# Hybrid S5 and short-convolution decoder step on eight cores: each 128x128 weight block of the transposed-output projections is multiplied in four parts of 32 columns

## The chip, the cores and the metric

One Trainium2 chip; the kernel runs as one program on its 8 cores, and no core sends anything to another. The time is the device time in microseconds (us) of the slowest core, and the number that is compared is the median of the runs. Cores 0 to 3 lie on one die, 4 to 7 on the other.

## What is computed

One layer of a decoder trunk for a new prompt of 512 rows and for 8 sequences of 8 rows each, all in float32. Cut to what matters here:

```python
proj = jnp.einsum('bld,dn->bln', x, w_in)                     # 2048 -> 10240 columns
u_a, z_a, b_c, c_c, h_c, z_c, g_a, g_c = jnp.split(proj, ...)
y_a = ssm_branch(u_a, ...)      # diagonal complex scan, GELU, y * sigmoid(y @ w_glu)
y_a = (y_a * silu(z_a)) @ w_out_a
y_c = (b_c * conv3(c_c * h_c) * silu(z_c)) @ w_out_c
out = (sigmoid(g_a) * y_a + sigmoid(g_c) * y_c) @ w_o
y = layernorm(alpha * x + out) * ln_g + ln_b
```

## The kernel before

Each core owns 80 rows (64 of the prompt and two sequences of 8) and needs all weights for them. The weights come in 232 "halves" of 128 x 1024 float32 (512 KB), in one order that is written out ahead (`STREAM`, `EVENTS`), through a ring of 8 buffers `raw`; SyncE issues a load when the half that held the buffer 8 places earlier is done (L478).

There are two ways in which a half is used.

- **Rows** (`three`, L539 to L541): ScalarE and VectorE split the half into a high and a low part (`wh` L725, `wl` L865), and TensorE multiplies it as the moving operand, 512 columns wide, three matmuls for each 128 x 512 block. So are done the 16 halves of `u` (also over the rows of the other cores, which the scan needs: 24 such matmuls a half, `u_half`) and the last 32, of `w_o`. Eight of the u halves stand at the beginning, and eight are spread among the others, one ahead of every six.
- **Turned** (`columns`, L673): the other 184 halves. Each is eight 128x128 blocks in plain float32. A block is the stationary operand, and x (or yT, yc, ya) of 80 rows, 82 for `cc` and `hc`, is the moving one, so the product comes out turned, 128 output channels on the partitions and 80 rows along them. TensorE waits for nothing here but the load (L663). In the profile one float32 matmul stands as two records each of LDWEIGHTS and MATMUL; I call one LDWEIGHTS with its MATMUL a pass. 184 halves of 8 blocks are 1472 matmuls and 2944 passes.

Between turned halves stand short groups of other float32 matmuls: `L615` (folding the old rows into a state, 64-column weights to two ranges of 64 partitions in turn, 16 matmuls in a group), `L633` (32 weight rows, 128 columns, 8 matmuls) and `L643` (the outputs of the scan: 32-column weights, 80 moving columns, to four ranges of 32 partitions in turn, 8 matmuls). Waits for more than one semaphore stand on TensorE's own instruction sequencer as separate instructions (L609 ahead of an L615 group, L663 ahead of some halves, L662).

Of the kernel before, what the change touches and what calls it, by code (L numbers as in the profile page):

```python
# [28 lines left out]
P = 128  # L29
# [32 lines left out]
QUAD = 4  # L62
# [27 lines left out]
JOBS += [("wo", n, KX // 2) for n in range(4)]  # L90
PER_SIDE = KX // 2
BETWEEN = 6


def steps_of_jobs():
# [8 lines left out]
    for i, (kind, n, halves) in enumerate(JOBS):  # L104
        for j in range(halves):
            if straight % BETWEEN == 0 and sided < PER_SIDE:
                ev.append(("u", h, 1, sided))
# [118 lines left out]
def build(nc, d):  # L226
# [3 lines left out]
    raw = sb("raw", [P, RING, HALF])  # L230
# [207 lines left out]
    def slot_of(s):  # L438

        i = STREAM_AT[s]  # L440
        return i % RING, 16 * (i // RING + 1)
# [21 lines left out]
    with nc.Block() as block:  # L463
# [68 lines left out]
        def _(pe):  # L532
# [119 lines left out]
            def columns(i, h, j):  # L652

                kind, n, halves = JOBS[i]
                slot, count = slot_of(("h", h))
                if kind == "outc" and j == 0:
                    pe.wait_ge(yc_ready, 2)
                if kind == "outa" and j == 0:
                    pe.wait_ge(ya_ready, 2)
                if i == 0 and j == 0:  # L660
                    for part in range(QUAD):
                        pe.wait_ge(xo_loaded[part], 16)  # L662
                pe.wait_ge(raw_loaded[slot], count)  # L663
                src = moving[kind]
                own = slice(HALO, XROWS) if src is xo else slice(0, ROWS)
                if kind in ("cc", "hc"):
                    own = slice(0, XROWS)
                m = own.stop - own.start
                per = halves // QUAD
                block_, first = j // per, j % per * QUAD * 2  # L670
                out = ps[:, BANK[i], block_ * m:(block_ + 1) * m]
                for kk in range(2 * QUAD):
                    ins = pe.matmul(out, raw[:, slot, kk * P:(kk + 1) * P], src[:, first + kk, own],  # L673
                                    start=first + kk == 0, stop=first + kk == per * 2 * QUAD - 1)
                return ins

            def rows(i, h, j):
# [10 lines left out]
            for e in EVENTS:  # L688
                if e[0] == "u":
                    u_half(*e[1:])  # L690
                    continue
                i = e[2] if e[0] == "half" else e[1]
                bank = BANK[i]
                if e[0] == "start":
                    if bank_jobs[bank]:

                        pe.wait_ge(bank_free[bank], bank_jobs[bank])
                    elif bank < NT:

                        pe.wait_ge(u_evac, NT + 1)  # L700
                        if bank == PK_BANKS[1]:
                            pe.wait_ge(pkT_ready, 2)
                    bank_jobs[bank] += 1
                    if JOBS[i][0] == "glu":
                        pe.wait_ge(yT_ready, 2)
                if e[0] == "half":
                    h, j = e[1], e[3]
                    ssm(h)
                    (rows if JOBS[i][0] == "wo" else columns)(i, h, j).then_inc(half_done, 1)
# [741 lines left out]
```

## Time and profile before

| | us |
|---|---|
| median of 3 runs | 526.18 |
| lowest and highest of these | 526.1, 695.58 |
| the profiled execution, its own time | 531.72 |
| its span on the slowest core (7) | 529.9 |
| spans of its eight cores | 511.5 to 529.9 |
| granted TensorE clock, cores | 0.967 to 0.993 |

The span is what the rows of the trace cover; 1.8 us of the execution's time lie outside it. Busy times of an engine are unions of its instructions, so the mean length of one instruction can be larger than its share of the busy time. PE is TensorE's multiplying side, PEld its weight loads. A q behind an engine's name means its sequencer. Of the runs, 695.58 stands apart from the other two.

### The profile page before, as it was taken

How to read it: one execution, taken by the hardware profiler on the slowest of the kernel's cores; microseconds unless marked ns; L12 is line 12 of the kernel's file. 1: busy time of each engine (PE TensorE's matmuls, PEld its weight loads, DVE VectorE, ACT ScalarE, POOL GpSimd, SP SyncE). 2: the span in 40 equal slices, each digit the busy share in tenths (PEclk: the TensorE clock that was granted, in tenths of full speed). 3: DMA queues.
4: the chain of work that ended last, by engine and by line, in shares of the span. 5: the costliest groups of instructions: out<-in, count | busy, mean ns of one | idle time of the engine just before them, and what ended most of it. 6: DMA issues, size and time to landing. Idle time of an engine off the chain costs nothing.

```text
span 529.9 us, 9307 instructions; the slowest of 8 cores (511.5 to 529.9 us)
## 1 busy us (share of the span) xinstructions
PE 499.6 (94%) x4042; PEld 459.5 (87%) x4042; DVE 231.2 (44%) x435; ACT 116.1 (22%) x146; POOL 48.7 (9%) x110
## 2 busy tenths in 40 slices
PE   3979999999999996999999999999999999999991
PEld 2868899899999996999999999999999999985560
DVE  2571254645100022244792646575751000178885
ACT  3452294414410200000000000000000000056771
POOL 4824720021000000000000000000000000000002
PEclk9989999999999997589999999999999999999997
DMA  7998866568665698767899888878889998999941
GB/s 223 294 330 277 251 196 228 190 229 274 202 227 191 216 267 262 237 190 233 251 267 383 292 271 265 278 231 288 281 262 289 313 341 294 288 299 333 388 195 49
DMA packets 40537, 137.43 MB, mean 259 GB/s; under 512 B 5472, under 2 KB 8032, under 8 KB 39744
## 3 DMA queue, kind: packets, MB, share of 16 engines
q1 hardware_dynamic: 40144, 132.57, 77.2%
q0 software_dynamic: 352, 4.26, 2.9%
q8 instruction: 32, 0.52, 0.4%
q14 instruction: 9, 0.07, 0.1%
HBM read 135.97 MB, written 0.84 MB: 258 GB/s over the span
## 4 chain that ended last, share of the span: by engine, by line
PE 82%; DMA 6%; DVE 5%; POOL 4%; issue 1%; ACT 1%; DVEq 0%; SPq 0%; POOLq 0%
PE ps L673 61%; PE ps L539 6%; PE ps L540 6%; PE ps L541 6%; DMA raw<-in_w 5%; PE ps L615 2%; DVE wl L865 1%; PE ps L633 1%; DMA par<-in_par 1%; POOL s_t L1238 1%; POOL s_p L1239 1%; PE ps L643 1%; DVE r_all L1215 1%; ACT wh L725 0%; POOL s_k L1242 0%
## 5 line engine op out<-in xcount | busy, mean ns | idle before, releaser
L673 PE MATMUL ps<-xo,raw 128*128 128x80 f32 (+1 forms) x2304 | 271.7, 281 | 4.0 <-DMA raw<-in_w 4.0
L673 PEld LDWEIGHTS ps<-xo,raw 128*128 128x128 f32 x2304 | 269.2, 198 | 6.2 <-DMA raw<-in_w 4.1
L865 DVE TENSOR_TENSOR wl<-raw,wh 128x1024 fp32r<-128x1024 f32 x48 | 60.9, 1297 | 74.3 <-ACT wh L725 73.7
L725 ACT ACTIVATE wh<-raw 128x1024 fp32r<-128x1024 f32 x48 | 50.4, 1057 | 44.3 <-DMA raw<-in_w 36.9
L1345 POOL TENSOR_TENSOR r_all<-r_all,ln_b 80x512 f32<-80x512 f32 x2 | 3.5, 1745 | 401.9 <-ACT r_all L853 401.9
L941 DVE TENSOR_TENSOR wp<-ps,b_sm 128x256 f32<-128x256 f32 x24 | 9.3, 416 | 67.4 <-PE ps L615 67.4
L539 PE MATMUL ps<-wh,xh 128*128 128x512 f32 x90 | 36.7, 408 | 1.2 <-DVE wl L865 1.2
L541 PE MATMUL ps<-wh,xl 128*128 128x512 f32 x90 | 36.3, 403 | 0.0
L540 PE MATMUL ps<-wl,xh 128*128 128x512 f32 x90 | 36.2, 402 | 0.0
L673 PE MATMUL ps<-yc,raw 128*128 128x80 f32 x256 | 28.9, 275 | 0.0
L673 PE MATMUL ps<-ya,raw 128*128 128x80 f32 x256 | 28.8, 275 | 0.0
L673 PEld LDWEIGHTS ps<-yc,raw 128*128 128x128 f32 x256 | 28.7, 192 | 0.0
L673 PEld LDWEIGHTS ps<-ya,raw 128*128 128x128 f32 x256 | 28.7, 192 | 0.0
L539 PE MATMUL ps<-wh,mh 128*80 128x512 f32 x64 | 25.6, 400 | 1.7 <-DVE wl L865 1.7
L540 PE MATMUL ps<-wl,mh 128*80 128x512 f32 x64 | 25.1, 393 | 0.0
L541 PE MATMUL ps<-wh,ml 128*80 128x512 f32 x64 | 25.0, 391 | 0.0
L539 PEld LDWEIGHTS ps<-wh,xh 128*128 128x128 f32 x90 | 17.2, 192 | 5.1 <-DVE wl L865 1.4
L541 PEld LDWEIGHTS ps<-wh,xl 128*128 128x128 f32 x90 | 17.3, 192 | 4.1
L540 PEld LDWEIGHTS ps<-wl,xh 128*128 128x128 f32 x90 | 17.2, 192 | 3.7
L795 ACT ACTIVATE st_out<-h_sc 128x12 f32<-128x12 f32 x16 | 2.7, 215 | 79.2 <-DVEq L1039 79.2
L925 DVE TENSOR_TENSOR sc_t<-Uc,ps 128x320 f32<-128x320 f32 x8 | 3.9, 487 | 31.0 <-PE ps L633 30.9
L539 PEld LDWEIGHTS ps<-wh,mh 128*80 128x80 f32 x64 | 9.4, 148 | 9.1 <-DVE wl L865 3.9
(196 smaller groups left out, 436.7 us busy)
## 6 DMA issues: line engine op xcount, KB each, us to landing
raw<-in_w SPq DMA_DIRECT2D x232, 512.0 KB, 5.6
pw<-pk_dram POOLq DMA_DIRECT2D x2, 2048.0 KB, 15.4
raw<-in_xp SPq DMA_DIRECT2D x8, 384.0 KB, 10.7
xo<-in_xo SPq DMA_DIRECT2D x4, 260.0 KB, 9.9
bz<-in_bz SPq DMA_DIRECT2D x1, 1024.0 KB, 9.3
cz<-in_cz SPq DMA_DIRECT2D x1, 1024.0 KB, 10.9
qrow<-pk_dram SPq DMA_DIRECT2D x8, 128.0 KB, 9.4
ln_g<-in_ln SPq DMA_DIRECT2D x1, 640.0 KB, 9.1
```

Of the source, the lines that this page charges most:

```text
L539: pe.matmul(out, xh_[:, k, :], w_h, start=first, stop=False)
L540: pe.matmul(out, xh_[:, k, :], w_l, start=False, stop=False)
L541: return pe.matmul(out, xl_[:, k, :], w_h, start=False, stop=last)
L615: ins = pe.matmul(ps[STATE * g:STATE * g + STATE, 4 + kt % 2, at:at + NT * GC], pw[ri][:, group * STATE:(group + 1) * STATE], u_pre[:, :, ...
L633: ins = pe.matmul(ps[:, 4 + j, at:at + ROWS], bz[rows_j, kt, ri, :], uT[rows_j, kt, :], start=True, stop=True)
L643: ins = pe.matmul(ps[32 * j:32 * j + 32, 2 + kt // 4, kt % 4 * ROWS:(kt % 4 + 1) * ROWS], cz[:, kt * QUAD + j, ri, :], h_sc[kt % 2][:, ri, ...
L673: ins = pe.matmul(out, raw[:, slot, kk * P:(kk + 1) * P], src[:, first + kk, own], start=first + kk == 0, stop=first + kk == per * 2 * QUA ...
L725: act.activation(high, words, ACT.Copy).then_inc(hi_ready, 1)
L865: tt(low, words, high.bitcast(F32), ALU.subtract).then_inc(lo_ready, 1)
L941: chain.mark(tt(of_tiles(out[:, ri, :, half, :]), x, y, ALU.mult))
L1215: return stt(r_all[:, cols], r_all[:, cols], mv[:, 0:1], ln_g[:, cols], ALU.subtract, ALU.mult)
L1238: link(ts(c["s_t"], x, scalar, None, op0))
```

## The change

In `columns`, the one matmul on a 128x128 block becomes four. Part `at` takes the weight columns `at` to `at + 32` and writes the partitions `at` to `at + 32` of the same place in PSUM, with the same moving operand. The start and stop marks are given to each part. Nothing else is changed: the loads, the waits, the order of the halves and what the other engines do are as before.

```diff
+WIDE = 32
...
                 for kk in range(2 * QUAD):
-                    ins = pe.matmul(out, raw[:, slot, kk * P:(kk + 1) * P], src[:, first + kk, own],
-                                    start=first + kk == 0, stop=first + kk == per * 2 * QUAD - 1)
+                    for at in range(0, P, WIDE):
+                        ins = pe.matmul(out[at:at + WIDE, :], raw[:, slot, kk * P + at:kk * P + at + WIDE],
+                                        src[:, first + kk, own], start=first + kk == 0,
+                                        stop=first + kk == per * 2 * QUAD - 1, skip_group_check=True)
```

On TensorE, ahead of and in the first two groups L615, the program reads before:

```order
L673 MATMUL ps<-xo,raw 128x80 x40
L600 MATMUL ps<-ident,u_own 128x80 x8
L673 MATMUL ps<-xo,raw 128x80 x8
L615 MATMUL ps<-u_pre,pw_55 64x64 x8
L615 MATMUL ps<-u_pre,pw_56 64x64 x8
L673 MATMUL ps<-xo,raw 128x80 x24
```

And after (one line was added above, so numbers are higher; a row's size is that of the output):

```order
L675 MATMUL ps<-xo,raw 32x80 x160
L601 MATMUL ps<-ident,u_own 128x80 x8
L675 MATMUL ps<-xo,raw 32x80 x32
L616 MATMUL ps<-u_pre,pw_55 64x64 x8
L616 MATMUL ps<-u_pre,pw_56 64x64 x8
L675 MATMUL ps<-xo,raw 32x80 x96
```

The groups between are untouched, and each x8, x24 or x40 on a turned half has become four times as many matmuls of 32 output partitions.

## Rows read from the trace of the kernel before

**Rows 1.** The page: the chain that ended last, by engine and by line.

```profile
PE 82%; DMA 6%; DVE 5%; POOL 4%; issue 1%; ACT 1%; DVEq 0%; SPq 0%; POOLq 0%
PE ps L673 61%; PE ps L539 6%; PE ps L540 6%; PE ps L541 6%; DMA raw<-in_w 5%; PE ps L615 2%; DVE wl L865 1%; PE ps L633 1%; DMA par<-in_par 1%; POOL s_t L1238 1%; POOL s_p L1239 1%; PE ps L643 1%; DVE r_all L1215 1%; ACT wh L725 0%; POOL s_k L1242 0%
```

**Rows 2.** The groups of L673: busy us, mean ns, idle before, releaser.

```profile
L673 PE MATMUL ps<-xo,raw 128*128 128x80 f32 (+1 forms) x2304 | 271.7, 281 | 4.0 <-DMA raw<-in_w 4.0
...
L673 PE MATMUL ps<-yc,raw 128*128 128x80 f32 x256 | 28.9, 275 | 0.0
L673 PE MATMUL ps<-ya,raw 128*128 128x80 f32 x256 | 28.8, 275 | 0.0
...
L673 PE MATMUL ps<-yT,raw 128*128 128x80 f32 x128 | 14.5, 275 | 0.0
```

**Rows 3.** The chain in order of time, start and length in us.

```profile
116.22 10.68 PE ps L673 x96
...
130.43 0.23 PE ps L539
...
396.14 75.21 PE ps L673 x672
```

**Rows 4.** TensorE in one L643 group, three narrow windows.

```profile
286.45 0.39 PE L643 MATMUL ps<-h_sc,cz 128*32 128x80 f32 x12
...
286.52 0.32 PE L643 MATMUL ps<-h_sc,cz 128*32 128x80 f32 x8
...
286.59 0.25 PE L643 MATMUL ps<-h_sc,cz 128*32 128x80 f32 x4
```

**Rows 5.** An L615 group: first matmuls, chain, and all durations (min/median/max ns).

```profile
240.78 0.34 PE L615 MATMUL ps<-u_pre,pw 128*64 128x64 f32 x4
...
240.85 1.08 PE ps L615 x32
...
L615 PE MATMUL ps<-u_pre,pw x256: 222/222/369, 192.6 to 254.9; 128*64 128x64 f32 x128
```

**Rows 6.** Waits on TensorE's sequencer near that group, first and last start.

```profile
L609 PEldq EVENT_SEMAPHORE  x1: 51/51/51, 238.7 to 238.7; - x1
...
L663 PEldq EVENT_SEMAPHORE  x1: 51/51/51, 241.9 to 241.9; - x1
```

**Rows 7.** First weight load and matmul after two idle times.

```profile
494.34 0.15 PEld L539 LDWEIGHTS ps<-wh,mh 128*80 128x80 f32 x1 [0.39 <-issue]
...
494.37 0.44 PE L539 MATMUL ps<-wh,mh 128*80 128x512 f32 x1
...
496.34 0.15 PEld L539 LDWEIGHTS ps<-wh,mh 128*80 128x80 f32 x1 [0.85 <-DVE wl L865]
...
496.34 0.45 PE L539 MATMUL ps<-wh,mh 128*80 128x512 f32 x1 [0.37 <-DVE wl L865]
```

**Rows 8.** Stall near 200 us: core 1's span; core 7's wait, chain, window.

```profile
core 1: 512.9 us, clock 0.993
...
PE ps L673 <- DMA raw<-in_w: 4.0, 1, 4.0
...
204.33 9.99 PE ps L673 x48
...
204.00:228.00 24.00, 23.67 (x154) 23.26 (x156) 2.69 (x6) 0.44 (x1) 0.00 (x0) 0.52 0.81 251
```

**Rows 9.** Windows of cores 7 and 1; last three: clock, DMA share, GB/s.

```profile
396.00:471.00 75.00, 75.00 (x679) 74.94 (x672) 13.33 (x25) 6.61 (x11) 0.00 (x0) 1.00 0.95 305
...
198.00:204.00 6.00, 6.00 (x73) 5.92 (x74) 2.55 (x6) 0.00 (x0) 0.00 (x0) 1.00 1.01 395
```

**Rows 10.** Sequencer waits, and the instruction queue (packets, MB, share).

```profile
L662 PEldq EVENT_SEMAPHORE  x2: 51/51/51, 61.4 to 61.5; - x2
...
L663 PEldq EVENT_SEMAPHORE  x27: 51/51/51, 61.6 to 462.0; - x27
...
q8 instruction: 32, 0.52, 0.4%
```

## The prediction, made before the changed kernel was run

> **What bounds the kernel now.** I read the chain of waits first. It is TensorE for 82% of the span, and the turned halves alone, L673, for 61% [rows 1]. The groups of that line, 2304 + 256 + 256 + 128, give 2944 passes (weight load plus matmul), and only 4.0 us of idle time lie ahead of them [rows 2]. So in these stages nothing but TensorE's own pace decides. That pace is the next thing to read: 672 passes take 75.21 us, 96 take 10.68 [rows 3], or 0.112 us (112 ns) each, whatever the source of the moving operand. A half is 16 passes, 1.79 us.
>
> The question is what one 128x128 block pass costs when it is four passes of 32 columns. Two things set it: how fast the array can take such parts, and how fast the sequencer can hand over four times as many instructions.
>
> **Part 1, the array.** The trace has the very form: L643 loads 32 weight columns and moves 80, to four partition ranges in turn. The last three rounds of a group begin at 286.45, 286.52 and 286.59, and the count falls from 12 to 8 to 4 [rows 4]. So four passes start together, and the next four follow 0.07 us later, although the last four end only 0.25 us after their start. The four parts run side by side, and for the array a 128-column block pass would cost 70 ns in place of 112. The array by itself would give 2944 x 42 ns = 124 us. If instead the parts ran one after the other, at those 70 ns each, a block pass would cost 280 ns; rows 4 exclude that.
>
> **Part 2, the supply of instructions.** A group L643 has 16 passes, and they can all have been waiting in TensorE's queue. How long that queue is can be read off the semaphore waits that the sequencer passes ahead of the array: the one in front of a group L615 is passed at 238.7 [rows 6], the group begins at 240.78 [rows 5]. At 0.112 us a pass the sequencer is 18 to 19 passes ahead. I take 18. So no group in this trace drains the queue, and rows 4 say nothing of a long stream.
>
> One place bounds it. The next such wait stands 48 passes behind the group's first one (32 of the group, and the 16 of the half behind it), and the sequencer passes it at 241.9 [rows 6]. From 240.78 on it has handled 48 - 18 = 30 passes in 1.1 us, 37 ns each; for the first 0.1 us of that it was held by a full queue, because the second pair of matmuls starts only then (the first four end 0.34 us after the start, and one lasts 0.22 [rows 5]). 0.1 us and two passes less give 1.0 us for 28, 36 ns. Read to a tenth of a us this is 34 to 38 ns. A queue with 18 passes of lead would have let it pass the wait when the group's 31st pass began, near 241.7; it came later, so I take the supply as the limit there, and 35 ns, near the low end because the wait instruction itself is in the count. It is an upper bound if something else held the sequencer. A second sign points the same way: after an idle time in which the sequencer itself had been waiting, the first matmul follows its weight load by 0.03 us, while with instructions queued behind a waiting load it follows in the same hundredth [rows 7]. The instructions then arrive some 30 ns apart, or at least not within a few ns.
>
> The sum over a block pass is the larger of 70 (array) and 4 x supply. From both sides: with the supply never short, 70; with 35 ns, 140; with 38, 152. The middle case where nothing changes is 28 ns. I take 140, because rows 6 are the only ones in which a stream longer than the queue is seen.
>
> Beside that row stands a rule that speaks for a gain. The Trainium skill, "TensorE: Matmul & The Clock Gate", section "Wait — 56ns, not 53.3ns?", says that matmuls never start less than about 25 ns apart however small they are, and that a sequencer decoding in microcode needs about 62 ns for each. Within the queue this trace does not agree with the first (four start within one round of 0.07 us), and rows 6 rule out the second for this kernel. Four times 25 would be 100 ns a block pass, an estimate from that page, and with it this change would win some 35 us; four times 62 would lose 400.
>
> **Part 3, the other terms.**
> - Turned passes: 2944 x (140 - 112) ns = +82.4 us, all on the chain.
> - The 27 waits L663 cost the sequencer time that was hidden by the lead; two such waits follow each other by 0.1 us [rows 10]. With no lead left: +2.7 us.
> - The u halves need the whole array, so there are some 20 changes between 32-column parts and 128-column weights that were none. At 0.1 us each, an estimate from the later first round of a group: +2 us (0 to 3).
> - The stall near 200 us. Core 7 waits 4.0 us for a weight load that stands behind the 3 MB for `bz`, `cz` and `qrow`, and then the granted clock is 0.52 for most of 24 us; 48 passes take 9.99 us, and the next 48 about as long [rows 8]. Core 1 has no such wait and ends at 512.9 [rows 8]. Slower halves leave the ring of eight loads 8 x 0.45 = 3.6 us more, so the wait nearly goes. And at half clock the array's round would be 140 ns, no more than the supply gives: 96 x (208 - 112) ns = 9.2 us goes as well, and of two L615 groups that ran at half speed at most the 1.08 us that each takes [rows 5]; I take 1.7 for both. Together -14.9 us. Had I not counted it, the forecast would be 15 us higher.
> - Code: 8832 more passes, each two instructions of 56 bytes if the 0.52 MB of the instruction queue [rows 10] are spread over the trace's 9307 instructions: 1.0 MB in addition to 137, 0.7%. Beside the weights it costs nothing, if it comes in time.
> - DMA is relieved: a half each 2.24 us is 234 GB/s, where now 305 flow [rows 9]. The end, the halves of `w_o`, runs as before.
>
> Sum on the profiled execution: 529.9 + 82.4 + 2.7 + 2 - 14.9 = 602.1 us of span, and 1.8 outside it, 603.9. The profiled execution is 5.5 us above the median, but the difference between executions lies in the stall that goes; from core 1, which has none, the same terms give 512.9 + 1.8 + 87.1 = 601.8. The forecast is **602 us**, slower by 14%.
>
> **Rivals.**
> 1. *The supply keeps up, and the kernel gets faster* (chance 0.25). The wait in rows 6 was then held by something other than the sequencer's pace. With 70 ns a half takes 1.12 us, and 512 KB in that time would be 468 GB/s. With its engines full, DMA moves 305 / 0.95 = 321 to 395 GB/s [rows 9], 1.33 to 1.63 us a half. The six turned halves between two u halves can use the u half's 24 x 0.23 = 5.6 us [rows 3] for their loads: 48 halves gain 0.67 us, 32 us. The other 136 gain 0.16 to 0.46, 22 to 63 us. The `w_o` halves then begin with an empty ring instead of a full one, and wait up to 12 us more. 526 - 54 + 12 = 484 at worst, 526 - 95 = 431 at best; I take 470. With a supply between 17 and 27 ns a pass it ends between this and 515. For it: rows 4. Against it: rows 6 and 7.
> 2. *About the same* (0.07): the supply is 27 to 29 ns, 108 to 116 a block pass, 515 to 536 us. Nothing but the width of the bound speaks for it.
> 3. *The supply limits and something more is lost* (0.15). Either the clock falls, now that the array stands idle between its rounds; the turned halves would not feel it, but eight u halves of 24 matmuls at 0.23 us [rows 3] would double, +45 us, 647. Or code comes late: a packet of 16 KB, some 146 passes, goes in 5 us in place of 16. No row shows how early it is fetched; at one missed microsecond for each of 61 more packets it would be 663. Against it: the clock is 1.00 in the long turned stretch [rows 9], and the only deep fall follows a wait of 4 us [rows 8].
>
> The forecast itself has 0.53. From these: faster by over 2% (which is about what a measurement of this kernel can tell from no change) 0.25, within 2% 0.07, slower 0.68. For 8 in 10 I take 485 to 650: it holds the forecast's own range (34 to 38 ns, with and without the stall, 590 to 640), the second rival, half of the third, and the upper part of the first, down to about 25 ns a pass. The likeliest case's own range is 585 to 640.
>
> **What would show it.** In the changed trace 64 passes of the turned line should take 2.2 us instead of 16 in 1.79, with matmuls coming at an even distance of about 35 ns, no rounds of four at 0.07 us, and the sequencer's waits L664 just ahead of the array and not 2 us ahead. The wait for `raw` near 200 us should be gone on all cores, DMA should move about 235 GB/s in the stretch before `w_o`. If instead rounds of four stand 0.07 us apart and TensorE waits for `raw` in every stretch, rival 1 is right. If the 24 matmuls of a u half stand 0.43 us apart, rival 3 is. The prediction fails with its supply figure: each 1 ns of it is 11.8 us.

## The result, and the profile of the changed kernel

The changed kernel takes **614.04 us** (median of 4 runs, 611.18 to 622.01), the kernel before 527.43 beside it on the same chip. The ratio is 1.163, with a 95% interval of 1.156 to 1.171: slower by 16%, 12 us above the forecast of 602. Of its cores the slowest in the profiled execution is core 5. In some runs the cores of one die show a lower clock and the time is longer; ratios and their intervals are without such runs (here 622.01, and 695.58 of the kernel before).

The page of the changed kernel first: busy times, then TensorE and its granted clock in 40 slices of the span, the instruction queue, and the chain by engine and by line.

```profile
span 611.2 us, 26971 instructions; the slowest of 8 cores (592.0 to 611.2 us)
...
PE 428.5 (70%) x12874; PEld 368.0 (60%) x12874; DVE 228.3 (37%) x435; ACT 116.2 (19%) x146; POOL 47.6 (8%) x110
...
PE   3999588788769555765566566667666566669992
...
PEclk9999988799898789888789998888877778888996
...
q8 instruction: 101, 1.65, 1.2%
...
PE 65%; issue 26%; DMA 4%; DVE 2%; ACT 1%; DVEq 0%; SPq 0%; ACTq 0%
```

Against [rows 1], 26% of the chain is now "issue": time in which TensorE waits for nothing that the profile shows. The groups say where (busy us, mean ns of one, idle time just before and what ended it):

```profile
L675 PE MATMUL ps<-xo,raw 128*32 128x80 f32 (+1 forms) x9216 | 199.9, 247 | 115.6 <-issue 115.5
...
L540 PE MATMUL ps<-wh,xh 128*128 128x512 f32 x90 | 39.3, 436 | 0.0
L675 PE MATMUL ps<-yc,raw 128*32 128x80 f32 x1024 | 27.6, 283 | 15.7 <-issue 15.7
...
L675 PE MATMUL ps<-ya,raw 128*32 128x80 f32 x1024 | 22.6, 252 | 13.2 <-issue 13.2
...
L675 PE MATMUL ps<-yT,raw 128*32 128x80 f32 x512 | 12.8, 272 | 5.0 <-issue 5.0
```

Busy are 199.9 + 27.6 + 22.6 + 12.8 = 262.9 us, less than the 343.9 of [rows 2] for the same work; 149.5 us of idle time come on top. Together 412.4 us, or 140 ns a block pass.

TensorE's waits (us in total, times, longest) show that the idle time is no even spacing, but 74 stalls:

```profile
PE ps L675 <- issue: 149.4, 74, 6.2
PE ps L566 <- ACT xh L728: 9.5, 1, 9.5
PE ps L616 <- issue: 4.8, 2, 3.3
PE ps L634 <- issue: 2.9, 2, 2.1
PE ps L557 <- issue: 2.3, 1, 2.3
```

There is no wait for `raw` any more, on any core; [rows 8] had one of 4.0 us. In order of time on TensorE (start, length, and in brackets the idle time before):

```profile
286.19 2.47 PE L675 MATMUL ps<-xo,raw 128*32 128x82 f32 x128 [2.35 <-issue]
...
499.95 3.78 PE L675 MATMUL ps<-yT,raw 128*32 128x80 f32 x128 [1.48 <-issue]
504.51 1.31 PE L675 MATMUL ps<-yT,raw 128*32 128x80 f32 x64 [0.79 <-issue]
505.64 1.28 PE L675 MATMUL ps<-yc,raw 128*32 128x80 f32 x63
509.54 4.06 PE L675 MATMUL ps<-yc,raw 128*32 128x80 f32 x128 [2.61 <-issue]
```

**What to see.** Between two stalls lie 128 passes, again and again (64 and 63 where the source changes: a wait L664 takes one of the places there, and the last matmul of the piece comes only behind the stall). 128 passes are 256 instructions, and the instruction queue moved 101 packets where [rows 10] had 32, 16 KB each (1.65 MB over 101). So a packet carries 256 instructions of 64 bytes, and TensorE stops at nearly every end of a piece of code, as I call what one packet carries (74 stalls; the turned line alone is 11776 passes, 92 pieces). Inside a piece the array runs at the pace of its rounds: 2.47 us are 32 rounds of 0.07 us and the end of the last pass. Where the granted clock is at its lower level for most of a piece (mean 0.62 and 0.59 over the pieces at 499.95 and 509.54) the piece takes 3.8 to 4.1 us, and the stall behind the first of them is 0.79 us.

Where does the packet fall? The DMA view of a window of 0.2 us (queue: packets, MB, share) in the piece that begins at 504.51 (64 and 63 passes):

```profile
q1 hardware_dynamic: 21, 0.07, 91.3%
q8 instruction: 1, 0.02, 28.0%
```

That window is 507.00 to 507.20, and the packet starts at 507.11: 2.6 us after work was taken up at 504.51, and 2.4 us before it is taken up again at 509.54. The packet itself is under way for 0.9 us. Over 443 such stretches of 128 passes with a stall behind them, on all eight cores, the medians are 2.1 us from the resumption to the packet and 2.4 us from the packet to the next resumption, together 4.5; the run itself is 2.47 and the stall 1.9 us.

Two windows for DMA (columns: window, its us, busy PE, PEld, DVE, ACT, POOL, clock, DMA share, GB/s), the first across the place of the old stall, the second ahead of `w_o`:

```profile
198.00:255.00 57.00, 32.76 (x1264) 29.37 (x1257) 13.49 (x30) 1.64 (x4) 0.00 (x0) 0.90 0.80 227
485.00:535.00 50.00, 33.56 (x1405) 31.47 (x1405) 4.88 (x10) 1.81 (x4) 0.00 (x0) 0.83 0.70 223
```

### The profile page after: what moved, and what is told of

It is laid out like the page before. It is cut to its first block, busy times and chain, and to the rows that moved or that the text cites. A ratio compares the mean times of both kernels' runs of the same rounds, so it can differ in the third digit from the quotient of the medians.

```text
span 611.2 us, 26971 instructions; the slowest of 8 cores (592.0 to 611.2 us)
## 1 busy us (share of the span) xinstructions
PE 428.5 (70%) x12874; PEld 368.0 (60%) x12874; DVE 228.3 (37%) x435; ACT 116.2 (19%) x146; POOL 47.6 (8%) x110
## 3 DMA queue, kind: packets, MB, share of 16 engines
q8 instruction: 101, 1.65, 1.2%
## 4 chain that ended last, share of the span: by engine, by line
PE 65%; issue 26%; DMA 4%; DVE 2%; ACT 1%; DVEq 0%; SPq 0%; ACTq 0%
PE ps L675 42%; PE ps L540 6%; PE ps L541 6%; PE ps L542 6%; DMA raw<-in_w 3%; PE ps L616 2%; DMA raw<-in_xp 1%; PE ps L634 1%; DVE wl L868 1%; ACT wh L728 1%; PE ps L644 0%; PE ps L566 0%; DVE r_all L1218 0%; PE ps L571 0%; DVEq L464 0%
## 5 line engine op out<-in xcount | busy, mean ns | idle before, releaser
L675 PE MATMUL ps<-xo,raw 128*32 128x80 f32 (+1 forms) x9216 | 199.9, 247 | 115.6 <-issue 115.5
L675 PEld LDWEIGHTS ps<-xo,raw 128*32 128x32 f32 x9216 | 183.3, 117 | 130.9 <-issue 129.2
L868 DVE TENSOR_TENSOR wl<-raw,wh 128x1024 fp32r<-128x1024 f32 x48 | 57.9, 1224 | 76.3 <-ACT wh L728 75.4
L540 PE MATMUL ps<-wh,xh 128*128 128x512 f32 x90 | 39.3, 436 | 0.0
L675 PE MATMUL ps<-yc,raw 128*32 128x80 f32 x1024 | 27.6, 283 | 15.7 <-issue 15.7
L541 PE MATMUL ps<-wl,xh 128*128 128x512 f32 x90 | 38.0, 423 | 0.0
L542 PE MATMUL ps<-wh,xl 128*128 128x512 f32 x90 | 37.7, 419 | 0.0
L675 PEld LDWEIGHTS ps<-yc,raw 128*32 128x32 f32 x1024 | 25.6, 140 | 17.4 <-issue 17.4
L675 PE MATMUL ps<-ya,raw 128*32 128x80 f32 x1024 | 22.6, 252 | 13.2 <-issue 13.2
L675 PEld LDWEIGHTS ps<-ya,raw 128*32 128x32 f32 x1024 | 20.7, 121 | 14.9 <-issue 14.9
L540 PE MATMUL ps<-wh,mh 128*80 128x512 f32 x64 | 26.2, 410 | 2.1 <-DVE wl L868 2.1
L540 PEld LDWEIGHTS ps<-wh,xh 128*128 128x128 f32 x90 | 18.4, 205 | 7.6 <-issue 2.9
L1185 DVE TENSOR_TENSOR sgc<-sgc,ps 128x320 f32<-128x320 f32 x4 | 1.9, 487 | 43.1 <-PE ps L675 43.1
## 6 DMA issues: line engine op xcount, KB each, us to landing
qrow<-pk_dram SPq DMA_DIRECT2D x8, 128.0 KB, 11.6
```

What stands on the lines that cost most here:

```text
L540: pe.matmul(out, xh_[:, k, :], w_h, start=first, stop=False)
L541: pe.matmul(out, xh_[:, k, :], w_l, start=False, stop=False)
L542: return pe.matmul(out, xl_[:, k, :], w_h, start=False, stop=last)
L675: ins = pe.matmul(out[at:at + WIDE, :], raw[:, slot, kk * P + at:kk * P + at + WIDE], src[:, first + kk, own], start=first + kk == 0, stop ...
L868: tt(low, words, high.bitcast(F32), ALU.subtract).then_inc(lo_ready, 1)
```

## The experiments

Three explanations of the stalls stood against each other: the sequencer's own rate (35 ns a pass, as predicted); a fixed stop at each piece's end; and a code piece that comes too late, because it is asked for only while the one before it runs. The last I came to in full only after the second set of runs. It says: the next packet (of instructions, here called code) is asked for when a piece is begun, and L us later work can go on; so a piece costs the longer of its own run and L.

### Two parts of 64 columns

```diff
-WIDE = 32
+WIDE = 64
```

> Each turned block in two parts of 64 columns (5888 passes in place of 11776 or 2944). Theory C (code comes in packets of 16 KB, 128 passes, and TensorE runs dry between them; such a packet cycle takes some 4.4 us): a packet now covers 64 block passes, which take the array 64 x 70 ns = 4.5 us, so the stalls called issue nearly vanish (under 15 us in all, where the changed kernel has 149), the weights' transfers become the limit, and the kernel takes 460 to 495 us, faster than both. Theory S (the prediction's: the sequencer hands over a pass each 35 ns): 2 x 35 = 70 ns a block pass, the same time, but with an even pace and no lumps. Rival A (two parts do not overlap or each change of part costs the array): 2944 block passes at 112 ns or more, 526 us or above.

Measured: 496.05 us (484.74 to 502.1, 5 runs), the kernel before 525.99 on that chip. TensorE's line in the slowest core (0), its waits, a stretch in order of time, and a window:

```profile
384.75 4.65 PE L675 MATMUL ps<-yT,raw 128*64 128x80 f32 x128 [1.59 <-issue]
391.00 2.44 PE L675 MATMUL ps<-yT,raw 128*64 128x80 f32 x64 [1.60 <-issue]
```

```profile
PE ps L675 <- issue: 42.7, 25, 3.8
```

```profile
340.00:410.00 70.00, 51.41 (x1403) 49.04 (x1404) 18.93 (x45) 3.84 (x11) 0.00 (x0) 1.00 1.00 324
```

A pass takes 36 ns here, with half the instructions, and a block pass 73; 128 passes take 4.65 us and in this stretch there is still a stall after each (25 in all, over the 46 pieces of the turned line). From one resumption to the next are 6.25 us, more than the 4.5 of the four parts. A sequencer that limits by itself, at 35 ns a pass, would hand over a piece in the same 4.5 us as with four parts and would not stop between two pieces, so this speaks against it; a fixed stop of 1.6 to 1.9 us at each piece fits as well as L does. What has grown is the load on DMA, whose engines are full here (share 1.00, 324 GB/s). The packet starts at 388.70, 3.95 us after the resumption and 2.3 ahead of the next. The forecast on record had stalls under 15 us, because it took 4.4 us for a packet under any load: they are 42.7 us, and the time is just outside its 460 to 495.

### 16 moving columns in place of 80

```diff
-                out = ps[:, BANK[i], block_ * m:(block_ + 1) * m]
+                out = ps[:, BANK[i], block_ * m:block_ * m + 16]
+                own = slice(own.start, own.start + 16)
```

> The four parts as in the changed kernel, but each multiplies 16 moving columns instead of 80 (the other columns of the product are left out). The array's work on a pass falls to a fifth, the code stays. Theory C: runs of 128 passes get shorter than 2.42 us, the stalls longer by as much, and the time stays within 3% of 614 us. Theory S: an even 35 ns a pass, same time. Rival A (array time and drains make up a good part): 40 us or more below 614.

Measured: 602.08 us (one run), core 6 at 600.2. Its waits and one stretch:

```profile
PE ps L676 <- issue: 210.2, 82, 7.0
```

```profile
457.29 1.91 PE L676 MATMUL ps<-yc,raw 128*32 128x16 f32 x128 [2.54 <-issue]
464.60 1.91 PE L676 MATMUL ps<-yc,raw 128*32 128x16 f32 x128 [5.40 <-issue]
```

A fifth of the array's work is left and the time is nearly the same: the array does not set it. But 128 passes, 256 instructions, go through in 1.91 us, 15 ns a pass and 7.5 ns an instruction. So the sequencer can hand over more than twice as fast as the 35 ns that the prediction rests on, and the sequencer's own rate falls as an explanation. The stalls have grown instead, from 149.4 to 210.2 us. The clock is the other thing that this run shows: it is 0.64 to 0.67 on the cores, 0.50 from 350 to 450 us, and the u halves pay for it (L540 of this kernel 42.1 us busy, against 39.3).

### A quarter of the weights loaded

```diff
-                sp.dma_start(words, d["xp" if k == "x" else "w"][n]).then_inc(raw_loaded[slot], 16)
+                if k == "h" and n not in ORDINAL and n >= 40:
+                    sp.dma_start(words[:, 0:QUAD * P // 2], d["w"][n][:, 0:QUAD * P // 2]).then_inc(raw_loaded[slot], 16)
+                else:
+                    sp.dma_start(words, d["xp" if k == "x" else "w"][n]).then_inc(raw_loaded[slot], 16)
```

> The four parts as in the changed kernel, but of each turned half from the 40th on only a quarter of its columns is loaded (the rest of the buffer keeps old data, so the product is not the reference's). DMA traffic in these stretches falls to a third or less. Theory C1 (a code packet is late because it shares the DMA engines with the weights): the stalls called issue shrink by half or more, 149 to under 75 us, and the time falls to 510 to 560 us. Theory C2 (the packet cycle is a fixed delay of the instruction supply): stalls and time stay, 595 to 615 us. Theory S: unchanged, 600 or more.

Measured: 543.89 us (one run), 70 less than the changed kernel. Core 5's waits, window and stretch:

```profile
PE ps L678 <- issue: 115.1, 78, 5.6
```

```profile
300.00:450.00 150.00, 100.74 (x4966) 93.00 (x4969) 62.12 (x173) 6.56 (x22) 0.00 (x0) 0.98 0.26 74
```

```profile
428.23 2.42 PE L678 MATMUL ps<-yT,raw 128*32 128x80 f32 x128 [1.51 <-issue]
432.25 2.42 PE L678 MATMUL ps<-yT,raw 128*32 128x80 f32 x128 [1.60 <-issue]
436.18 2.42 PE L678 MATMUL ps<-yT,raw 128*32 128x80 f32 x128 [1.51 <-issue]
```

At 74 GB/s instead of 223 the stalls shrink, but do not go: the forecast had them under 75 us, and they are 115.1. The packet starts at 433.87, 1.6 us after the resumption at 432.25, and 2.3 us ahead of the next. Over 541 stretches the medians are 1.2 and 2.5 us, L = 3.7, against 4.5 with the full loads. So the first leg depends on the other traffic and the second does not. From one resumption to the next the medians are 4.6 us with the full loads and 3.75 here; times the 92 pieces of the turned line (11776 passes) that is some 76 us, an estimate, and the span is 69 us shorter. The profile books it in three places: 34 us less stall, 24 us less busy time in the turned line (262.9 to 238.8), and some 5 us in the u halves, both of these with a higher clock (0.957 for 0.897).

### Both together

The two edits above in one kernel.

> Both of the above: 16 moving columns and light loads, so that nearly nothing but the supply of code is left in the turned halves (product and loads partly left out). The interval of 16 KB code packets is then the supply's own: with C1 2.5 to 3.5 us, and the kernel takes 440 to 520 us; with C2 4.4 us, and it takes about 600. If the sequencer's pace between packets matters, the runs of 128 passes show it: 35 ns a pass is 4.5 us, the array's former pace 2.4 us, anything below is new.

Measured: 552.15 us (551.59 and 552.71), with core 6 at 549.8.

```profile
437.58 1.91 PE L679 MATMUL ps<-yT,raw 128*32 128x16 f32 x128 [1.45 <-issue]
441.33 1.91 PE L679 MATMUL ps<-yT,raw 128*32 128x16 f32 x128 [1.84 <-issue]
444.94 1.26 PE L679 MATMUL ps<-yT,raw 128*32 128x16 f32 x79 [1.71 <-issue]
```

This is the cleanest place of the set. The passes are 0.5 us a piece faster than in the run before. In these rows the pieces follow each other by 3.75 and 3.6 us, against 4.0 and 3.9; over all stretches with a stall behind them the median is 3.75 us in both kernels. So what the array saves comes back as stall, and the packet starts 1.2 us (median) after the resumption in both. Its start hangs on the beginning of the piece, not on its end: that is what speaks for "asked for when the one before is begun". In whole the kernel is even 8 us slower than with 80 columns: the clock is 0.50 from 300 to 450 us (0.65 to 0.70 over the whole span), and the three groups of the u halves are busy for 126.8 us, 110.4 there. The forecasts, 440 to 520 us or about 600, both missed: light traffic shortens the wait for a packet, but less than the first had it.

### Whole blocks at the end, or at the start, of each code piece

Some blocks are multiplied whole again, chosen by where their instructions fall in a piece of 256, by a table of one bit a block.

```diff
+WHOLE = bin(int("18007fff8007f001fffe...", 16))[3:]
...
-                    for at in range(0, P, WIDE):
-                        ins = pe.matmul(out[at:at + WIDE, :], raw[:, slot, kk * P + at:kk * P + at + WIDE],
+                    wide = P if WHOLE[2 * QUAD * done[0] + kk] == "1" else WIDE
+                    for at in range(0, P, wide):
+                        ins = pe.matmul(out[at:at + wide, :], raw[:, slot, kk * P + at:kk * P + at + wide],
...
+                done[0] += 1
```

At the end (822 of the 1472 blocks whole):

> The four parts of the changed kernel, except that a block whose instructions fall among the last 64 of a piece of code (256 instructions; every stall of the changed kernel stands at the same place of such a piece) is multiplied whole, as before: 822 of 1472 blocks whole, 650 in four parts. Theory C (the next piece is asked for a fixed number of passes ahead of the end and takes 2.8 to 5 us, so the passes ahead of the end must be slow enough to cover it): the stalls called issue fall from 149 us to under 20, the array's own time in the turned halves is 1644 x 0.112 + 5200 x 0.019 = 283 us in place of 330 of before, the weights' transfers limit, and the kernel takes 480 to 505 us. Theory B (only the number of pieces counts, wherever the slow blocks stand): 62 pieces in place of 101, stalls of some 90 us, 570 to 590 us.

Measured: **515.3 us** (510.34 to 518.42, 4 runs), the kernel before 528.14; ratio 0.973 (0.967 to 0.978). The stalls came under 20 us as forecast, the time not into its 480 to 505.

At the start (838 whole):

> The same mixture with the whole blocks in the first 64 instructions of each piece instead of the last: 838 whole, 634 in four parts, 61 pieces. Theory C: the passes ahead of each end are as fast as in the changed kernel, so each piece stalls some 2.2 us, about 110 us in all, and the kernel takes 565 to 605 us, at least 60 us slower than with the whole blocks at the end. Theory B: the same as at the end within 2%.

Measured: 539.62 us (532.52 to 566.7, 5 runs), ratio 1.0145 (1.008 to 1.021). The forecast of 565 to 605 on record for this kernel was wrong. The waits of each, slowest core, end first:

```profile
PE ps L678 <- issue: 11.6, 10, 2.5
```

```profile
PE ps L678 <- issue: 27.2, 17, 4.5
```

I had taken the place in the piece for the thing that counts, and expected stalls at every piece wherever the cheap passes stood last. Instead both have few. What they share is the time of a piece: 5.64 us (median) in the stretches of 128 passes that can be seen in either, about as long as the 4.5 to 6.6 us that a packet takes. This is what led me to L. The place counts too, for the rest. From the 156th of the 1472 blocks on the two tables are the same, so both kernels run the same instructions in the same order there, and only the ends of the pieces fall elsewhere, by 64 instructions. A reason could be the queue: TensorE has some 18 passes waiting in its queue, and these are 2.0 us of work when they are whole and 0.3 when they are parts. That reason is argued, not shown. Of the 29 us between the two spans (508.5 and 537.8) 16 are stalls; the rest goes with the clock (0.962 and 0.934 on these cores), and why the one kernel's falls more is open.

### Two parts, with whole blocks at the end

The same with `WIDE = 64` and 457 blocks whole.

> Two parts of 64 columns as in e1, with the blocks in the last 64 instructions of each piece whole: 457 whole, 1015 in two parts. Theory C: the remaining stalls of e1 (42.7 us in the profiled execution) fall under 12, but the loads already limit e1 in its later stretches (326 GB/s), so the time falls by little, 478 to 492 us against 496. Theory B: no shorter than e1, 490 to 505.

Measured: 497.39 us (493.9 to 499.72, 5 runs), ratio 0.943 (0.938 to 0.948) to 528.14. The stalls of the turned line are gone from the list, and another wait has taken the first place:

```profile
PE ps L678 <- DMA raw<-in_w: 15.2, 5, 6.2
```

So where the code comes in time, TensorE runs into its weights, and hiding the code wins nothing over plain two parts (ratio 0.929, below). The forecast of 478 to 492 us missed.

### The kernel before with a quarter of the weights

The load edit of above in the kernel before.

> The kernel before with the light loads of e3 (a quarter of the columns of each turned half from the 40th on; the product is not the reference's). Its turned halves are bound by TensorE at 112 ns a block pass with no stalls for code, so nothing but the wait near 200 us and the slow clock behind it goes: 510 to 518 us, hence e3's 544 is 26 to 34 us of loss that light traffic does not take away. If the loads slow the passes themselves, it falls below 505.

Measured: 521.95 and 539.26 us, the first with spans of 511.9 to 520.1 us, where [rows 8] have a core without the stall at 512.9. The turned line waits for nothing any more. With whole blocks less traffic is worth at most the stall near 200 us (6 us between the medians of before and the faster run here, where the forecast had 10 to 18). So the 70 us that light loads give to the four parts are not passes that lighter traffic makes faster by itself: they come from code that arrives earlier, and with it a higher clock.

### Two parts and a quarter of the weights

> Two parts as in e1 with the light loads of e3 (a quarter of the columns of each turned half from the 40th on; the product is not the reference's). Theory M (the next piece of code is asked for when the present one is begun; it comes after 3.6 us with light DMA traffic, 4.5 at 220 GB/s and 6.5 when the engines are full): a piece of 128 passes runs 4.65 us here, longer than 3.6, so the stalls of e1 go, issue falls from 42.7 to under 8 us, and the kernel takes 395 to 430 us, or as much more as the scan's work on VectorE adds. Theory D (each end of a piece costs a fixed 1.5 us whatever runs ahead of it): 46 pieces still stall some 60 us, 450 us or more.

This is the test between L and a fixed stop. Two parts run for 4.65 us a piece, more than the 3.7 us of light traffic, so by L no stall should be left; a fixed stop at each end of a piece would leave them all. Measured: 435.23 us (one run), 430 to 433 on the slower cores; the forecast had 395 to 430, or more by the scan's work on VectorE. Waits and a stretch, core 7:

```profile
PE ps L647 <- DVEq L1045: 15.2, 7, 5.0
PE ps L543 <- DVE wl L871: 11.2, 6, 4.0
PE ps L569 <- ACT xh L731: 8.7, 1, 8.7
PE ps L678 <- issue: 3.5, 2, 3.1
```

```profile
328.79 11.86 PE L678 MATMUL ps<-yc,raw 128*64 128x80 f32 x338
340.48 5.70 PE L678 MATMUL ps<-yT,raw 128*64 128x80 f32 x160
```

338 passes without a stop, across two ends of a piece, and 3.5 us of stalls instead of 42.7. The fixed stop falls. What binds next are VectorE's steps for the scan and for the low parts.

### Two parts again

The kernel of the first experiment, timed more closely, since it beats both kernels.

> The kernel of e1 once more, for an interval against the kernel before: 488 to 500 us, ratio 0.93 to 0.95.

Measured: **488.5 us** (483.44 to 498.63, 6 runs), the kernel before 527.33; ratio 0.929 (0.920 to 0.937). Its slowest core (1) still has the stalls:

```profile
PE ps L675 <- issue: 43.6, 28, 3.2
```

### What the runs say together

| kernel | a piece's own run, us | L, us (GB/s) | the longer | stall left |
|---|---|---|---|---|
| before | 14.3 | 4.7 (231 to 305) | run | none |
| four parts | 2.47 | 4.5 (223) | L | 149.4 us |
| four parts, light loads | 2.43 | 3.7 (74) | L | 115.1 |
| two parts | 4.65 | 6.6 (324) | L | 42.7 |
| two parts, light loads | 4.65 | 3.3 (106) | run | 3.5 |
| four parts, half the blocks whole | 5.64 | between 4.5 and 6.6 | about equal | 11.6 and 27.2 |

For the three kernels with stalls L is the sum of the two legs over the stretches of 128 passes that have a stall behind them, on all cores (443, 541 and 136 of them). For two parts these are the slower pieces only, as many have no stall.

**Where a piece has no stall** its end can be counted. The kernels have the same instructions ahead of the turned halves, and nearly all stalls of the changed kernel stand where the count of TensorE's records (weight loads, matmuls and waits) is 187 more than a multiple of 256. In the kernel before 160 such ends lie inside turned halves. If the sequencer is 18 passes ahead of the array, it reaches them 2.0 us before the array does, and the next packet starts 2.3 us after that (median; 0.8 to 3.7 in eight of ten), for instance this one at 406.80 (the slowest core, window 406.70 to 406.90), where the array comes to the end of the piece at 406.96:

```profile
q8 instruction: 1, 0.02, 62.7%
```

With a quarter of the loads it is 0.7 us. So the packet starts near the beginning of a piece even where the piece then runs 14.3 us. A packet asked for at a fixed number of instructions ahead of the end would start as late in the piece here as in the changed kernel, where 2.1 of 2.47 us have passed; here it is 2.3 of 14.3. In the same way two parts have 3.6 us over all their ends (160), stalled or not, and 0.9 with light loads (351). With 2.4 us for the second leg, which is measured only where there is a stall, these give the 4.7 and 3.3 of the table, and 6.0 for two parts. The asking itself stands in no record; only the packet's start does.

## Why the prediction was right, and where it was not

The direction and the size came out as forecast: 16% slower against 14%, inside the range, and 140 ns a block pass on the number. **But the step that gave the 140 failed.** It was Part 2, "the supply of instructions": 35 ns a pass, as a steady pace of the sequencer. The sequencer hands over a pass in 15 ns (16 columns), and in the changed kernel the array goes through a piece in 2.47 us. The 140 ns are L = 4.5 us over the 32 block passes of a code piece. That four times 35 ns is the same number is chance: with the loads cut to a quarter it is 3.93 / 32 = 123 ns, with an unchanged sequencer.

Point by point:

- **The array, 70 ns for four parts: right.** 32 rounds in a piece of 2.47 us.
- **Supply, 35 ns: wrong in kind.** I noted that the 37 ns of [rows 6] were "an upper bound if something else held the sequencer", gave that one quarter, and then took it for a gain. Something else held it. What it was is open. The instruction packets nearest to it start at 234.23 and 244.25, so no packet stands between the two waits at 238.7 and 241.9. But the array itself took 34 ns a pass in that group (32 in 1.08 us [rows 5]), so a sequencer held back by a full queue would show nearly the same rate; only the 0.2 us from 241.7 to 241.9 spoke for a rate of its own. [Rows 7] were too weak to carry a rate.
- **Code traffic at nothing, "if it comes in time": the term that failed.** I costed the bytes (0.7% of the traffic), and not the delay of a packet. The third rival had the mechanism, code that comes late and is asked for at an unknown moment, and its place (a packet lasts 128 passes, I had 146), but priced it as a microsecond on top of a slow supply. It took the supply's place. And the clock of 1.00 that I set against this rival says nothing about it.
- **"Matmuls at an even distance of about 35 ns, no rounds of four at 0.07 us": wrong.** 128 passes come in rounds of 0.07 us, and then nothing comes for 2 us.
- **The waits of L664, +2.7: no cost shows.** The last one ahead of the yc passes of 505.64 is passed at 505.3, 0.34 us ahead, which is 18 passes at 19 ns: the queue's lead is there as before.

```profile
L664 PEldq EVENT_SEMAPHORE  x1: 51/51/51, 505.3 to 505.3; - x1
```

- **The stall near 200 us: right,** gone on all cores.
- **DMA at 234 GB/s: right within 5%** (223 and 227).
- **The clock: missed.** Its mean is 0.897 on this core, 0.967 before. Here it is at half (0.50 from 183.20 to 185.20) behind a stall of 4.15 us, and comes back within 6:

```profile
183.24 1.01 PE L675 MATMUL ps<-xo,raw 128*32 128x80 f32 x19 [4.15 <-issue]
...
185.20 0.63 PE L542 MATMUL ps<-wh,xl 128*128 128x512 f32 x1
185.63 0.63 PE L540 MATMUL ps<-wh,xh 128*128 128x512 f32 x1
...
190.09 0.40 PE L541 MATMUL ps<-wl,xh 128*128 128x512 f32 x1
190.33 0.39 PE L542 MATMUL ps<-wh,xl 128*128 128x512 f32 x1
```

Matmuls of a u half stand 0.43 us apart and then 0.23. The three groups of the u halves take 39.3 + 38.0 + 37.7 = 115.0 us busy, 5.8 more than before (36.7 + 36.2 + 36.3). The third rival had +45 for u halves that all run at half clock. Most of the low clock falls on turned passes instead, and there a slower piece only shortens the stall behind it (3.78 us with 0.79 behind it, above, where a fast piece has 2.47 and 1.9).

**The sum.** The span grew by 611.2 - 529.9 = 81.3 us, 72.2 were forecast. In the turned line I had 82.4 + 2.7 + 2 - 13.2 = 73.9, and it grew by 412.4 - 347.9 = 64.5, the 4.0 us wait of before counted. Outside it I had -1.7, and 16.8 came: 5.8 of the clock, 4.8 + 2.9 + 2.3 = 10.0 of the same stalls where they fell into L616, L634 and L557, and 1.0 that is left over. So two misses of 9 and 18 us partly cancel, which is luck too.

**A rule beside it.** The stalls at every 256 instructions stand in the rows above. The Trainium skill, "Runtime: NRT & Kernel Launch", section "Instruction fetch mechanics", has the same unit: code comes in blocks of 16 KiB, 256 instructions, by a DMA queue of the sequencer's own, and the next block is fetched while the present one runs. The trace agrees with that. It adds that the cost of crossing a boundary is "mostly hidden", as instructions leave more slowly than code arrives; the kernel before agrees (14 us a piece, no stall), this one does not (2.47 us a piece, 1.9 us lost at each).

The Trainium skill's floor of some 25 ns between starts ("TensorE: Matmul & The Clock Gate", section "Wait — 56ns, not 53.3ns?"), which I had set against my sum, does not hold here either: a stretch of 128 passes runs at 19 ns each, and with 16 columns at 15.

## What to carry to other kernels

Count the instructions of a busy engine per us, not only their cost: on these runs a piece of 256 instructions that is done sooner than 3.7 us (light traffic) to 6.6 us (DMA full) is followed by a stall, however fast the passes in it are. Splitting a 128-column weight block paid as long as a piece stayed near that (two parts, 7% faster), and cost 16% beyond it. And a rate read from one place with another explanation open is a bound, whatever number it agrees with.

## What was not expected of the hardware

- An instruction packet of 16 KB starts 1.2 us after the piece before it is begun at 74 GB/s of other traffic, 2.1 at 223 and 4.2 at 324 (medians), and work goes on 2.4 to 2.5 us after its start in all of them.
- TensorE took 256 instructions in 1.91 us, 7.5 ns each.
- With 16 moving columns the granted clock was 0.50 in the long turned stretch (350 to 450 us with full loads, 300 to 450 with light ones); with 80 columns and light loads it was 0.98 from 300 to 450 us, with about as many stalls (78, against 82 and 78).
- Where a piece runs 14.3 us and nothing stalls, its successor's packet still starts near the piece's beginning: 2.3 us after the sequencer gets there, 0.7 with light loads (medians over 160 ends).
